# Query projection as two stacked products a slice, and half of the gate weights' low parts on GpSimd

### Which function is being tuned?

```python
h = rmsnorm(x, norm_w)
proj = jnp.einsum('bsd,de->bse', h, w_in)              # x, z, q, k, v, z, b, a
lru_x, lru_z, dn_qkv, dn_z, dn_b, dn_a = jnp.split(proj, SPLITS, axis=-1)
# group A: conv, block gates, linear recurrence, gated norm with lru_z
qkv = jax.nn.silu(causal_dwconv(dn_qkv, dn_conv_w))    # four taps
q, k, v = jnp.split(qkv, [DN_KEY_DIM, 2 * DN_KEY_DIM], axis=-1)
q = l2norm(q.reshape(B_, S_, 8, 128)) * (128 ** -0.5)  # x * rsqrt(sum(x*x) + EPS)
k = l2norm(k.reshape(B_, S_, 8, 128))
o = gated_delta_rule(q, k, v, g, beta)                 # eight heads
y_dn = gated_rmsnorm(o, dn_z, dn_norm_w)
y = jnp.concatenate([y_lru, y_dn], axis=-1)
return rmsnorm(x + jnp.einsum('bse,ed->bsd', y, w_out), final_norm_w)
```

### What was edited?

The high and low parts of the activations become two planes of one tile, so that one matmul takes 132 columns of each, the 128 own tokens and a halo of 4. The query product has two matmuls a slice of 128 input features (weights high, weights low) where it had three of 256 columns. The low-times-low product is added to the sum by it. ScalarE copies the second half of the result to `q_low`, VectorE adds it to the first half in PSUM, and the taps then read the sum. The low part of the odd gate blocks goes from VectorE to GpSimd, ahead of the next key block's. On ScalarE the high part of the odd gate block comes ahead of the first query tap. EPS is added to the sums of squares of the keys by the instruction that masks the diagonal, and the separate addition goes.

```diff
@@ -46,6 +46,8 @@
 PASSES = 3
 BIG = 2 * KT * PASSES
 OWN = S - P
+HALO = 4
+QCOLS = P + HALO
 GATES = NH * NC
 SERIES = 8
 GATE_STEPS = 15 + SERIES
@@ -53,7 +55,7 @@
 Z_PARTS = 4
 SMALL_PER_HEAD = 3
 INV_HEADS = 4
-STATS = 9
+STATS = 8
 
 
 INV_DVE = ((6, 0, 4), (7, 4, 8), (8, 8, 12))
@@ -245,8 +247,8 @@
         invT_blocks = nc.dram_tensor("invT_blocks", [NH, QB, NC, B32, B32], F32).ap()
 
 
-        hT_hi = sb("hT_hi", [P, KT, S], F32R)
-        hT_lo = sb("hT_lo", [P, KT, S], F32R)
+        hT = sb("hT", [P, 2, KT, S], F32R)
+        hT_hi, hT_lo = (hT[:, i, :, :] for i in range(2))
         keys = sb("keys", [P, NH, S])
         grams = sb("grams", [P, NH, NC, P])
         w_raw01 = [sb(f"w_raw{i}", [P, KT * P]) for i in range(2)]
@@ -262,6 +264,7 @@
         xx = sb("xx", [P, NC, 2 * B32])
         zz = sb("zz", [P, NC, 2 * B32])
         queries = sb("queries", [P, NH, P])
+        q_low = sb("q_low", [P, QCOLS])
         attn_w = sb("attn_w", [P, NH, P])
         consts = sb("consts", [P, 2 * P + NC])
         par = sb("par", [P, N_PAR])
@@ -346,7 +349,7 @@
         gl_ps = pair2[:, HALF:HALF + GATES]
         kk_ps = pair2
         z_ps = pair3[:, 0:HALF]
-        q_ps = pair3[:, HALF:HALF + 2 * P]
+        q_ps = pair3[:, HALF:HALF + 2 * QCOLS]
         qk_ps = pair3[:, HALF + 2 * P:HALF + 3 * P]
         qq_ps = pair3[:, HALF + 3 * P:HALF + 4 * P]
         gate_i_ps = [pair3[:, 0:HALF], pair2[:, 0:HALF]]
@@ -393,7 +396,8 @@
         gate_act, gate_dve, gate_pe = sem("gate_act"), sem("gate_dve"), sem("gate_pe")
 
         v_half, v_first, v_tapped, edge_kept = (sem(n) for n in "v_half v_first v_tapped edge_kept".split())
-        tap_first, tapped, q_first, q_tapped = (sem(n) for n in "tap_first tapped q_first q_tapped".split())
+        tap_first, tapped, q_copied, q_summed, q_first, q_tapped = (
+            sem(n) for n in "tap_first tapped q_copied q_summed q_first q_tapped".split())
         q_ready, v_ready = sem("q_ready"), sem("v_ready")
         z_gated = sem("z_gated")
         stat_step, key_root = sem("stat_step"), sem("key_root")
@@ -705,7 +709,11 @@
                         low(q_unit(h))
                     if h >= 2:
                         clear_lower(h - 2, q_unit(h))
+                    if h > 0:
+                        low(z_unit(2 * h + 1))
                     low(k_unit(h + 1) if h + 1 < NH else x_unit(0))
+                    if h == 0:
+                        low(z_unit(1))
                     if h >= 1:
                         decay_gap(h - 1)
                 for l in range(NH):
@@ -792,9 +800,16 @@
                 def key_tap(h):
                     first_tap(conv_k(h), k_unit(h), keys[:, h, :], pp[h % 2][:], dn_col(TAPS - 1, K_J, h))
 
+                def query_low(h):
+
+                    act.wait_ge(projected[1], q_unit(h)[1] + 1)
+                    if h > 0:
+                        act.wait_ge(q_summed, h)
+                    nc.scalar.activation(q_low[:], q_ps[:, QCOLS:2 * QCOLS], ACT.Copy).then_inc(q_copied, 1)
+
                 def query_tap(h):
-                    act.wait_ge(projected[1], q_unit(h)[1] + 1)
-                    nc.scalar.activation(queries[:, h, :], q_ps[:, P:2 * P], ACT.Copy,
+                    act.wait_ge(q_summed, h + 1)
+                    nc.scalar.activation(queries[:, h, :], q_ps[:, HALO:QCOLS], ACT.Copy,
                                          scale=par[:, dn_col(TAPS - 1, Q_J, h):dn_col(TAPS - 1, Q_J, h) + 1]) \
                         .then_inc(q_first, 1)
 
@@ -1008,8 +1023,9 @@
                         gate_second()
                     if h >= 1:
                         key_silu(h - 1)
+                    query_low(h)
+                    high(z_unit(2 * h + 1))
                     query_tap(h)
-                    high(z_unit(2 * h + 1))
                     if h > 0:
                         high(k_unit(h + 1) if h + 1 < NH else x_unit(0))
                         key_tap(h)
@@ -1178,6 +1194,12 @@
                             low(z_unit(2 * h + 2))
                         tap(conv_k(h), i, keys[:, h, :], pp[h % 2][:], dn_col(i, K_J, h))
 
+                def query_sum(h):
+
+                    dve.wait_ge(q_copied, h + 1)
+                    nc.vector.tensor_tensor(q_ps[:, 0:QCOLS], q_ps[:, 0:QCOLS], q_low[:], ALU.add) \
+                        .then_inc(q_summed, 1)
+
                 def query_taps(h):
                     for i in range(1, TAPS):
                         if i == 1:
@@ -1185,7 +1207,7 @@
                         else:
                             dve.wait_ge(q_tapped, 3 * h + i - 1)
                         col = dn_col(i, Q_J, h)
-                        nc.vector.scalar_tensor_tensor(out=queries[:, h, :], in0=q_ps[:, P - i:2 * P - i],
+                        nc.vector.scalar_tensor_tensor(out=queries[:, h, :], in0=q_ps[:, HALO - i:QCOLS - i],
                                                        scalar=par[:, col:col + 1], in1=queries[:, h, :], op0=ALU.mult,
                                                        op1=ALU.add).then_inc(q_tapped, 1)
 
@@ -1237,13 +1259,13 @@
                     dve.wait_ge(scored, 2 * h + 2)
                     nc.vector.tensor_copy(attn_w[:, h, :], qk_ps).then_inc(qk_copied, 1)
                     stat(nc.vector.tensor_tensor(q_diagonal, qq_ps, ident, ALU.mult))
-                    stat(nc.vector.tensor_tensor(diagonal[:].rearrange("p (c i) -> p c i", i=C),
-                                                 kk_ps[:].rearrange("p (c i) -> p c i", i=C),
-                                                 ident.unsqueeze(1).to_broadcast([P, NC, C]), ALU.mult))
+                    stat(nc.vector.scalar_tensor_tensor(out=diagonal[:].rearrange("p (c i) -> p c i", i=C),
+                                                        in0=kk_ps[:].rearrange("p (c i) -> p c i", i=C), scalar=EPS,
+                                                        in1=ident.unsqueeze(1).to_broadcast([P, NC, C]), op0=ALU.add,
+                                                        op1=ALU.mult))
                     stat(nc.vector.reduce_sum(key_sq[:, h, :], diagonal[:].rearrange("p (c i) -> p c i", i=C), axis=AX))
                     stat(nc.vector.reduce_sum(q_eps[:, h:h + 1], q_diagonal, axis=AX))
                     stat(nc.vector.tensor_scalar(q_eps[:, h:h + 1], q_eps[:, h:h + 1], EPS, EPS * P, ALU.add, ALU.mult))
-                    stat(nc.vector.tensor_scalar(key_sq[:, h, :], key_sq[:, h, :], EPS, None, ALU.add))
                     stat(nc.vector.reciprocal(key_w[:, h, :], key_sq[:, h, :]))
                     dve.wait_ge(gate_act, 8)
                     stat(nc.vector.tensor_tensor(key_w[:, h, :], key_w[:, h, :], beta[:, h, :], ALU.mult))
@@ -1474,8 +1496,8 @@
                     if h >= 2:
                         stats(h - 2)
                         gram(h - 2)
+                    query_sum(h)
                     query_taps(h)
-                    low(z_unit(2 * h + 1))
                     if h == 0:
                         gate_series()
                     inverse_rows(h)
@@ -1639,9 +1661,10 @@
                     if h > 1:
                         pe.wait_ge(stat_step, STATS * (h - 2) + 1)
                     for d in range(KT):
-                        for n, (w, hh) in enumerate(((w_hi, hT_hi), (w_hi, hT_lo), (w_lo, hT_hi))):
-                            mm = nc.tensor.matmul(q_ps, w[buf][:, d * P:(d + 1) * P], hh[:, d, OWN - P:S],
-                                                  start=(d == 0 and n == 0), stop=(d == KT - 1 and n == PASSES - 1))
+                        for n, w in enumerate((w_hi, w_lo)):
+                            mm = nc.tensor.matmul(q_ps.rearrange("p (j s) -> p j s", j=2), w[buf][:, d * P:(d + 1) * P],
+                                                  hT[:, :, d, OWN - HALO:S],
+                                                  start=(d == 0 and n == 0), stop=(d == KT - 1 and n == 1))
                     mm.then_inc(projected[buf], 1)
 
                 def gate_path(u):
```

### Where does the old version spend its time?

How to read it: one execution, slowest core, us unless ns; L and a number is a source line. 1 busy time by engine, 2 the same in 40 slices (tenths; PEclk the granted TensorE clock), 3 DMA queues, 4 the chain that set the end, 5 groups by cost and what they waited for, 6 DMA issues and landing times.

```text
span 572.0 us, 8722 instructions; the slowest of 8 cores (566.5 to 572.0 us)
## 1 busy us (share of the span) xinstructions
PE 512.3 (90%) x3282; PEld 399.7 (70%) x3282; DVE 389.2 (68%) x703; ACT 324.2 (57%) x540; POOL 253.7 (44%) x217
## 2 busy tenths in 40 slices
PE   0689999999999979997999987999999999889994
PEld 0466778788888868765677755777877777766763
DVE  2566757977888998676989997854555546474432
ACT  3743475564575471675777749353555555455652
POOL 0735142435243358998588871821101103013561
PEclk9989999999999999998999989999999999798999
DMA  7701336744674603213021101204114022202530
GB/s 200 261 1 42 143 112 158 169 126 99 188 183 124 172 11 100 102 47 104 28 60 48 46 8 37 53 2 128 48 45 100 2 81 86 79 6 69 192 105 37
DMA packets 38601, 51.49 MB, mean 90 GB/s; under 512 B 25568, under 2 KB 27040, under 8 KB 38560
## 3 DMA queue, kind: packets, MB, share of 16 engines
q1 hardware_dynamic: 38560, 50.94, 31.6%
HBM read 47.22 MB, written 3.70 MB: 89 GB/s over the span
## 4 chain that ended last, share of the span: by engine, by line
PE 52%; DVE 16%; POOL 13%; ACT 6%; DMA 6%; issue 5%; SPq 1%; DVEq 0%; ACTq 0%; POOLq 0%
PE pp L1605 14%; PE pp L1627 12%; POOL w_lo L643 7%; PE pair L1643 3%; ACT w_hi L750 3%; PE pair L1974 3%; DMA w_raw<-in_w_q 3%; PE pair L1992 3%; PE pair L1846 2%; PE pair L1715 2%; POOL dg_inv L476 2%; POOL zz L472 2%; DVE work L1205 2%; PE pair L1999 2%; DMA keys<-in_wab 2%
## 5 line engine op out<-in xcount | busy, mean ns | idle before, releaser
L643 POOL TENSOR_TENSOR w_lo<-w_raw,w_hi 128x1024 fp32r<-128x1024 f32 x29 | 71.4, 2463 | 162.1 <-ACT w_hi L750 162.1
L1605 PE MATMUL pp<-hT_hi,w_hi 128*128 128x512 f32 x256 | 105.5, 412 | 4.6 <-DVE hT_lo L1149 3.8
L1605 PE MATMUL pp<-hT_hi,w_lo 128*128 128x512 f32 x256 | 101.6, 397 | 0.0
L1605 PE MATMUL pp<-hT_lo,w_hi 128*128 128x512 f32 x256 | 101.2, 395 | 0.0
L1363 DVE SCALAR_TENSOR_TENSOR work<-work,eglast,pair 128x128 f32<-128x128 f32 x48 | 16.5, 347 | 68.9 <-PE pair L1999 68.7
L1605 PEld LDWEIGHTS pp<-hT_hi,w_hi 128*128 128x128 f32 x256 | 48.8, 190 | 19.9 <-issue 5.3
L1627 PE MATMUL pp<-hT_hi,w_hi 128*128 128x512 f32 x128 | 56.7, 443 | 2.5 <-DVE work L1205 2.1
L1605 PEld LDWEIGHTS pp<-hT_lo,w_hi 128*128 128x128 f32 x256 | 48.8, 191 | 11.4 <-issue 1.7
L1627 PE MATMUL pp<-hT_hi,w_lo 128*128 128x512 f32 x128 | 56.5, 441 | 0.0
L1605 PEld LDWEIGHTS pp<-hT_hi,w_lo 128*128 128x128 f32 x256 | 48.9, 191 | 10.4
L750 ACT ACTIVATE w_hi<-w_raw 128x1024 fp32r<-128x1024 f32 x36 | 37.9, 1054 | 29.7 <-PE pp L1605 18.7
(11 more groups left out here) (259 smaller groups left out, 1250.4 us busy)
## 6 DMA issues: line engine op xcount, KB each, us to landing
grams<-in_xT SPq DMA_DIRECT2D x8, 512.0 KB, 12.3
w_raw<-in_w_k SPq DMA_DIRECT2D x8, 512.0 KB, 4.2
w_raw<-in_w_z SPq DMA_DIRECT2D x8, 512.0 KB, 5.2
work<-in_w_z SPq DMA_DIRECT2D x8, 512.0 KB, 4.9
work<-gc_rows SPq DMA_DIRECT2D x8, 512.0 KB, 7.2
w_raw<-in_w_x SPq DMA_DIRECT2D x8, 512.0 KB, 4.1
w_raw<-in_w_v SPq DMA_DIRECT2D x8, 512.0 KB, 3.5
w_raw<-in_w_o SPq DMA_DIRECT2D x8, 512.0 KB, 3.5
```

What stands on the lines that cost most here:

```text
L643: nc.gpsimd.tensor_tensor(w_lo[buf][:], w_raw[RAWS[unit][0]][:], w_hi[buf][:].bitcast(F32), ALU.subtract).then_inc(lo_split[buf], 1)
L1605: mm = nc.tensor.matmul(dst[:, cols], w[buf][:, d * P:(d + 1) * P], h[:, d, cols], start=(r == 0), stop=(r == PASSES * KT - 1))
```

### What were the times without the change?

| | before |
|---|---|
| median of 3 runs | 573.54 us (572.81 to 575.05) |
| profiled execution | 573.57 us |
| span of its slowest core | 572.0 us |
| TensorE busy | 512.3 us (90%) |
| VectorE busy | 389.2 us (68%) |
| ScalarE busy | 324.2 us (57%) |
| GpSimd busy | 253.7 us (44%) |

### What was predicted before the run?

TensorE was taken to set the pace through the eight heads, busy 19.80 of 20.00 us. Saving 8.0 us on query products less about 0.8 near the last head gave 7.2 us: 566.3 us, between 563.5 and 571.0.

### Did it help?

The kernel now needs 0.66% more time.

The changed kernel takes 577.73 us (median of 10 runs) beside 574.02 us for the kernel before (10 runs): the ratio is 1.0066 with a 95% interval of 1.0043 to 1.0089, so it is slower by about 3.7 us. In some executions the cores of one die show a lower granted clock and take longer; the medians are of all executions, and the ratios leave those out. The profiled execution took 577.08 us, and its slowest core, core 1, spans 575.5 us.

The account below looks back on a forecast made before the run.

Parts of the forecast that it names:

- The size of the saving on TensorE: Query product in each head: sixteen matmuls of 264 columns take 2.15 us instead of 3.14, 1.0 us less a head.
- lies beside that queue: Added work runs outside TensorE's queue in each head; the taps' extra 1.5 us hide in 3.67 us of key matmuls.
- the moved low part: On GpSimd: costs 2.41 us where VectorE needed 1.39, ends about 0.8 us after the key product; next key low part on time.
- the later query taps: After the query product: ScalarE copy, VectorE add and another ScalarE turn, some 1.5 us more, hidden behind 3.67 us of key matmuls.
- what VectorE gains and loses: VectorE: loses 1.39 us of low part and 1.42 of EPS addition, gets some 0.36; only slack, except near the last head.
- the odd 1.42 us addition of EPS: On VectorE: the addition of EPS to eight columns goes, taking 1.42 us off VectorE's work.
- A saving in all eight heads: TensorE's query products: 1.0 us less in every head, 8 us over eight heads.
- The loss near the last head: Scores wait 3.0 us for a gram there; most of the last microsecond may be lost, about 0.8 us off the gain.
- The strongest way to the other side: Longer wait delays ScalarE's high part, GpSimd's low part 1.4 us later in seven heads: about 576.5 us; slower given 0.04.

### Why was the prediction wrong?

The forecast was 566.3 us, between 563.5 and 571.0, and faster; the kernel took 577.7 us and is slower by 0.66%.

**Main cause.** VectorE has little slack in heads 6 and 7 (busy 17.5 of 19.5 us and 20.1 of 21.1 on a typical core, core 2, before), where it also works on rows of the triangular inverse, subtractions and products of 0.2 to 0.4 us whose inputs both lie in SBUF. Each that starts while GpSimd makes the low part of a weight block, or runs another operation that reads SBUF, waits for its end. The change brings three such meetings into head 6, where there were none, and the eight instructions there span 7.0 us instead of 2.1; in head 7 it is 9.5 instead of 4.9. TensorE waits 2.0 us for a low part on VectorE in head 6 and 7.9 us (before 3.0) ahead of the last scores, so that the stretch from the first query product to the last scores grows from 155.4 to 158.2 us. With these rows alone moved behind the key taps (VectorE's multiply-adds on the key product) of their head, the changed kernel took 573.8 us, a ratio of 0.9986 to the kernel before instead of 1.0066; the same move on the kernel before gave 1.0007, and there it adds 3.5 us to the stretch. The Trainium skill, page "SBUF — State Buffer", section "Who interferes with whom", says that a VectorE instruction with two SBUF inputs contends with a GpSimd instruction that reads SBUF, and that the loser blocks until the other is done. The trace agrees: the row ends at 174.20 us and the GpSimd low part at 174.10, while the key taps, which read PSUM and SBUF, keep their 1.28 us beside it. A row beside a GpSimd operation that only writes, a memset, takes 0.36 us, as it does with GpSimd idle.

**Where the missing time lies.** The forecast's terms put the stretch at 148.2 us (155.4 less 7.2), 10 us under what core 2 took. Of these, 6.8 us stand from the seventh query product on, in heads 6 and 7, where the collision is, 3.1 in the first two heads and 0.1 between. The rows moved later gave back 3.7 us of the 6.8; as the move itself costs the kernel before 3.5 us, how the rest divides between the collision and a fuller VectorE is not shown.

**The size of the saving on TensorE: right.** The query product was to take 2.15 us instead of 3.14. It took 2.21, and four middle heads took 74.1 us instead of 78.0, close to the 1.0 us a head that was forecast.

**The added work "lies beside that queue" of TensorE: the step that failed.** The forecast priced the moved low part by GpSimd's own schedule and the later query taps (VectorE's multiply-adds on the query product) by TensorE's slack, and took what VectorE gains and loses as slack only. The first two are right for TensorE's next product in the middle heads: the low part takes 2.4 us on GpSimd as forecast, and the taps end 1.1 us later behind their product, where 1.5 had been put. Both miss what GpSimd and the delay do to VectorE. With the low parts moved in the kernel before and nothing else, the time was 581.8 us (ratio 1.0097 to the kernel before, run beside it) and the rows took 7.9 and 10.3 us. With the change kept and the low parts put back on VectorE it was 581.9 us (1.0109) and the rows took 5.9 and 8.1: the taps come about 1.1 us later, and the rows, which had ended 0.2 us ahead of GpSimd's key low part, run into it. Each part does it by itself, and that is why undoing one of them gave nothing.

**That VectorE loses "the odd 1.42 us addition of EPS": mis-sized.** This addition of a constant to eight columns takes 0.17 us when GpSimd is idle; the 1.42 us are the mean of one such addition and six of 1.4 to 1.9 us, each a wait for GpSimd's low part, behind whose end it ends by 0.03 us. With the addition gone, the wait passed to the next instruction that GpSimd holds up, a product of eight columns with two SBUF inputs, 0.17 us before and 1.07 after. About 0.4 us a head was really saved on core 2 and 0.4 to 0.5 on the others, not 1.4: over seven heads the addition took 8.9 us there and the product 1.2, and now the product takes 7.5. The reciprocal between the two, 0.20 us, is not held up. The Trainium skill, same page and section, says that a VectorE operation of this kind (`tensor_scalar`), where its operands allow it, can enter a mode with two ports that also contends with GpSimd; the 1.42 and 0.17 us agree with a wait, and do not show the mode.

**A saving in all eight heads: the count was wrong as well.** The first two heads gain nothing: the first three query products stand 37.9 us apart instead of 36.8. After the second product only 4 key matmuls follow (0.9 us), not 16, and the taps now come behind more work on ScalarE, so the scores of head 0 wait 2.6 us for them instead of 0.8. After the first, the saved microsecond turns into a longer wait for VectorE ahead of the transposes of the a and b projections, 2.2 us instead of 1.3.

**The loss near the last head** was put at about 0.8 us. The time from the last query product to the last scores grew by 4.2 us and that of the head before by 1.4, the shorter product included.

**The clock** was not in the forecast. On 22 of 40 cores of kernels with the 2.2 us wait ahead of these transposes the granted clock falls to half (1.2 of 2.4 GHz) near 58 us, on 2 of 32 cores of kernels with 1.2 or 1.3 us. One such core needs 42.6 us between its first and third query product, a core without it 37.9. In the wait of 7.9 us ahead of the last scores it falls as well, to half for 10.2 us on seven of the eight cores; before, with 3.0 us there, three cores fell near that place, for 3.4 to 6.8 us. The metric is that of the slowest core, and in the profiled executions that moved by 3.5 us where the median core moved by 2.2. In the kernel with the rows moved later, eight matmuls whose result is not used shortened the early wait from 2.2 to 1.2 us; the early fall went from five cores to one, and the time stayed the same (574.3 and 573.8 us). What the fall costs the slowest core is therefore not settled.

The strongest way to the other side had been put as a later key low part on GpSimd in each head, 576.5 us. That the time came near is chance, as it came another way: in the middle heads the key low part came in time (TensorE's waits for it sum to 0.3 us).

### What carries over to other kernels?

Before work goes to GpSimd, or a chain ahead of small VectorE operations grows by a microsecond, look at which VectorE operations with two SBUF inputs will then run beside a GpSimd operation that reads SBUF, and at what they delay: a product of 0.25 us can take 2.3. An odd duration of a tiny instruction (1.42 us for eight columns, 0.17 elsewhere) can be a wait in disguise, and removing the instruction can hand most of the wait on. Where undoing either half of a change brings nothing back, test the mechanism itself by a change of order, and run the same change of order on the kernel before as a control.

### What was not expected of the hardware?

- The wait for GpSimd falls on an instruction that was already free to run: the trace shows it as a long busy time of VectorE (2.31 us for 128 x 87), with no idle time ahead of it, and it counts into the busy share.
- A wait of TensorE that grows from 1.3 to 2.2 us goes with a fall of the granted clock on about half of the cores, and not on the others with the same wait: of two cores of one run, core 1 waits from 56.8 to 59.0 us and falls at 59.1, core 2 waits from 54.7 to 56.9 us and does not fall.
- One matmul over two planes of 132 columns costs what its 264 columns cost together: from start to start 0.128 us, beside 0.124 us for 256 columns in one piece, which is the ratio of the columns.
- What GpSimd does decides: in heads 6 and 7 all 56 rows that start while it makes a low part or runs another operation on SBUF inputs end 0.04 to 0.22 us behind it, and the seven that start beside a memset take 0.36 us, as without it. The reciprocal of eight columns keeps its 0.20 us beside a low part.
